# Gate products as steps of their own between attention steps, and a narrower last projection block, in a two-layer mixer trunk

## The chip, the cores and the metric

The kernel runs on one core of a Trainium2 chip. The metric is the device time of one execution in microseconds, as the median of several runs: 2291.08 us for the kernel before (three runs, 2291.03 to 2291.97). Names of engines: PE is TensorE, DVE is VectorE, ACT is ScalarE, POOL is GpSimd, SP is SyncE, whose queue issues the weight loads here. The granted clock of PE is given as a share of 2.4 GHz; it has two levels, 1.00 (2.4 GHz) and 0.50 (1.2 GHz), so a mean between them tells how a stretch was divided.

## The reference, cut to what matters

A decoder trunk of two layers, 256 tokens, width 1024. Each layer first mixes tokens and then runs a feed-forward part (dense in layer 0, eight experts in layer 1). The change concerns the token mixing alone:

```python
(nq, nkc, nvc, nks, nvs, nkw, nvw, ngate, rq, rk, rv, rg,
 fq, fk, fv, ff, mg) = jnp.split(h @ w_in, points, axis=-1)
o_nsa = native_sparse_attention(...)     # 3 kinds of scores (cmp, sel, win) x 2 groups
o_ret = retention(...)
o_fox = forgetting_attention(...)
gates = jax.nn.sigmoid(mg.astype(jnp.float32)).reshape(B, T, 3, D_MODEL)
merged = (gates[:, :, 0] * (o_nsa @ w_read_nsa)
          + gates[:, :, 1] * (o_ret @ w_read_ret)
          + gates[:, :, 2] * (o_fox @ w_read_fox))
return (merged @ w_out).astype(h.dtype)
```

The columns of w_in before mg are 4384 wide; mg is 3 x 1024 columns. The gates mg depend on h alone, not on any attention result.

## The kernel before

All weights pass through one pipeline. SP loads chunks of 1 MB (128 partitions x 2048 columns) into six buffers `raw`. Each chunk is used in two halves of 1024 columns: ACT copies a half to `w_hi` in a rounded type (line 1028), DVE subtracts to get the rest, `w_lo` (line 1341), and PE multiplies each tile three times (lines 568 to 570: hi with lo, lo with hi, hi with hi). There are four slots for split halves (`HL`), and ACT and DVE run three halves (`AHEAD`) ahead of PE: `use(n)` on these engines splits up to three halves past the chunks of the step, and a split waits until PE has used the half that stood in its slot. A chunk of 512 output columns for all 256 tokens takes 24 matmuls of 128x512 on PE.

The order of the mixing part is written out by hand in `STEPS` (line 182), and every engine walks this list in its own loop, each in order: SP to load, PE to multiply, ACT and DVE for their share of each step. The kinds of step are:

- `w j`: the block j of 512 columns of h @ w_in, two chunks, 48 matmuls; DVE copies the two token tiles from the accumulator to `proj`. Block 8 covers columns 4096 to 4608, of which 288 are used. In layer 0 the w steps also carry parts of the conditioning sums on DVE (`acc`, line 1357).
- `k i`: the parts of the compression; `k 1` multiplies 256-column weights against `win`.
- `a c`: transposes of q and k and the scores of call c, with copies by ACT and masks and maxima by DVE. `b c`: the values of call c, after ACT's exponentials. The nine calls (line 175) are cmp, sel, win, cmp, sel, win, ret, fox, fox, numbered 0 to 8. The exponentials of call c+1 stand on ACT in step b c.
- `f 0`: the forget gates. `o m`: transposes of the attention output m (0 nsa, 1 ret, 2 fox), split by ACT (`oT_hi`) and DVE (`oT_lo`).
- `m m half`: the merge of one output and one half of the width. PE multiplies two chunks of gate columns against h, then waits for `oT_ready` and multiplies one chunk of the read-out weights. ACT waits until the gate product is done and takes two sigmoids into `gate` (line 1221). DVE (`merge`, lines 1546 to 1561) waits for both and adds gate times read-out to `merged`.

After `w 7` the list before is: a 4, b 3, a 5, b 4, a 6, b 5, o 0, a 7, b 6, m 0 0, o 1, a 8, b 7, m 0 1, m 1 0, b 8, m 1 1, o 2, m 2 0, m 2 1. Accumulators are four banks `pA` taken in turn. In the ret call (a 6) ACT first takes a Silu over `rg` (line 1199), then copies the transposes. `evacuated` makes PE wait until its transposes have been copied out before it uses them.

Of the kernel before, what the change touches and what calls it, by code (L numbers as in the profile page):

```python
# [23 lines left out]
F32 = mybir.dt.float32  # L24
# [35 lines left out]
WBLK = 9  # L60
PROJ = WBLK * W
assert PROJ >= C_MG and WBLK % 3 == 0
FFB = FF // W
# [165 lines left out]
def build(nc, a, table, out):  # L229
    ctx = ExitStack()  # L230
    with ctx:
# [24 lines left out]
        h_lo = sb("h_lo", [P, KB, SEQ], F32R)  # L256
        rows = [sb(f"rows{i}", [P, P]) for i in range(DEPTH)]
        cols = sb("cols", [P, DEPTH, P])
# [37 lines left out]
        ret_st = sb("ret_st", [P, 20])  # L296
        o_part = sb("o_part", [P, HG * HD])
        end_work = here[0]

        y = sb("y", [P, TT, D], at=area + 4096)  # L300
# [127 lines left out]
        def _(sp):  # L428
            b = Books()

            def load(src, kb=CK):
                g = b.raw.take()
                slot = raw[b.raw.slot(g)]
                if g >= RAW or b.raw.loops:
                    sp.wait_ge(raw_done, b.raw.done(g - RAW, 2))
                sp.dma_start(slot[:, :].rearrange("p (k n) -> p k n", k=kb), src).then_inc(landed[b.raw.slot(g)], 16)

# [29 lines left out]

            def block8_sources(w, c0):
                return [(chunk_rows(w, k * CK * P, c0),) for k in range(2)]

# [10 lines left out]
            for l in range(DEPTH):  # L481
                for kind, *which in STEPS:
                    if kind == "w":
                        srcs = block8_sources(a["w_in"][l], which[0] * W)
                    elif (kind, which) == ("k", [1]):
                        srcs = [(chunk_rows(a[name][l], half * 8 * P, 0, CMP_HID, 8), 8)
                                for name in ("cmp_k_w1", "cmp_v_w1") for half in range(2)]
                    elif kind == "m":
                        m, half = which
                        srcs = block8_sources(a["w_in"][l], C_MG + m * D + half * W)  # L490
                        srcs.append((chunk_rows(a[("w_read_nsa", "w_read_ret", "w_read_fox")[m]][l], 0, half * W),))
# [55 lines left out]
        def _(pe):  # L547
# [240 lines left out]
            for l in range(DEPTH):  # L788
# [3 lines left out]
                for kind, *which in STEPS:  # L792
                    at = b.hl.n // 2
                    if kind == "w":
                        product([take_A(), take_A()], of(h_hi, h_lo) if which[0] != ORDER[0] else of_h(n_h[0] - 3), 2)
                    elif kind == "k":
                        compression(which[0], l)
                    elif kind == "f":
                        pe.wait_ge(ls_ready, l + 1)
                        dst = take_O()  # L800
                        ls = fox[:, 3, :].rearrange("p (t h) -> p t h", t=TT)
                        mm(dst[:, 0:8], tri, ls[:, 0, :])
                        mm(dst[:, 8:16], ones, ls[:, 0, :], True, False)
# [91 lines left out]
                else:  # L895
# [31 lines left out]
                    with rounds(pe, 0, items, {b.raw: 42, b.hl: 84, b.T: 22, b.O: 2, G: EFB, U: EFB, av: EFB, xv: 1}):  # L927
# [89 lines left out]
        def _(act):  # L1017
# [12 lines left out]
            def split_to(at):  # L1030

                while b.hl_in.n < min(at, b.end):
# [5 lines left out]
                    if h >= HL or b.hl_in.loops:  # L1038
                        act.wait_ge(half_used, b.hl_in.done(h - HL))
                    copy(w_hi[b.hl_in.slot(h)][:, :], raw[b.raw.slot(g)][:, i * HALF:(i + 1) * HALF]).then_inc(hi_ready, 1)  # L1040
                    for _ in range(i * BEHIND.get(h // 2, 0)):
# [132 lines left out]
            for l in range(DEPTH):  # L1174
# [4 lines left out]
                for at_step, (kind, *which) in enumerate(STEPS):  # L1179
# [28 lines left out]
                    elif kind == "o":  # L1208
                        m = which[0]
                        for q in range(2):  # L1210
                            pt, free = T_in()
                            copy(oT_hi[m][:, 2 * q:2 * q + 2, :], pt[:, :].rearrange("p (k n) -> p k n", k=2)).then_inc(oT_hi_ready, 1)
                    else:
                        v = use(2)
                        act.wait_ge(half_used, b.hl.done(v))
                        if n_m[0]:
                            act.wait_ge(g_used, n_m[0])
                        n_m[0] += 1
# [103 lines left out]
        def _(dve):  # L1322
# [9 lines left out]
            def split_to(at):  # L1332


                while b.hl_in.n < min(at, b.end):
# [209 lines left out]

            def merge(m, half):
                use(2)
                skip(b.A, 2)
                v = use(1)
                for t in range(TT):  # L1550
                    pa, free = A_in(v)
                    if t == 0:
                        dve.wait_ge(A_free[b.A.slot(b.A.n - 2)], b.A.before(b.A.n - 2) + 1)
                    dst = merged[t][:, half * W:(half + 1) * W]
# [8 lines left out]
            def values(c, l):  # L1563
# [39 lines left out]
                for t in range(TT):  # L1603
# [7 lines left out]
                    else:  # L1611
                        part = o_part[:, :].rearrange("p (h d) -> p h d", h=HG)
                        V.tensor_tensor(part, src, cf, ALU.mult).then_inc(free, 1)
# [9 lines left out]
            for l in range(DEPTH):  # L1623
# [12 lines left out]
                for kind, *which in STEPS:  # L1636
                    at = b.hl.n // 2
                    if kind == "w":
                        v = use(2)
                        for t in range(TT):  # L1640
                            src, free = A_in(v)
                            V.tensor_copy(proj[:, t, which[0] * W:(which[0] + 1) * W], src[:, :]).then_inc(free, 1)
                        dve.drain().then_inc(proj_ready, 1)
# [13 lines left out]
                    elif kind == "o":  # L1657
                        m = which[0]
                        for q in range(2):
# [228 lines left out]
```

## Time and profile before

| what | value |
|---|---|
| median of three runs | 2291.08 us |
| span of the profiled execution, first to last instruction | 2284.4 us |
| median less span | 6.7 us |
| PE busy | 2031.1 us, 89% of the span |
| DVE busy | 1671.6 us, 73% |
| ACT busy | 1237.7 us, 54% |
| chain that ended last, by engine | PE 78%, DVE 13%, ACT 4% |
| mean granted clock of PE | 0.925 |

How to read it: busy shares are means over a span with unlike stages. The mixing part of layer 0 runs from about 60 to 480 us, that of layer 1 from about 750 to 1110 us; the dense part lies between them and the experts fill the rest from 1170 us. Only the mixing parts are touched by the change, so they have to be read by themselves, in stretches that follow the steps. Times in the rows are microseconds from the start of the span; one execution was profiled.

### The profile page before, as it was taken

The page shows a single profiled execution, that of the slowest core. Times are in us where ns is not written, and L with a number is a line of the kernel's source. Part 1 is how long each engine was busy: PE and PEld are TensorE (multiplying, and loading weights), DVE is VectorE, ACT ScalarE, POOL GpSimd, SP SyncE. Part 2 cuts the span into 40 slices and gives each one's busy share as a digit, 9 for nine tenths or more (in the row PEclk, how much of TensorE's full clock was granted, in tenths as well). Part 3 has the DMA queues.
Part 4 walks back from the last instruction along what each step waited for, and adds up shares of the span by engine and source line. Part 5 has one row for each costly group of instructions (what it writes and reads, how often), then busy time and mean ns, then how long its engine had stood idle before and what let it go on. Part 6 is the DMA issues. An engine that isn't in the chain of part 4 may idle for free.

```text
span 2284.4 us, 27874 instructions
## 1 busy us (share of the span) xinstructions
PE 2031.1 (89%) x9132; PEld 1635.1 (72%) x9140; DVE 1671.6 (73%) x2024; ACT 1237.7 (54%) x1572; POOL 82.9 (4%) x133
## 2 busy tenths in 40 slices
PE   2778888989997889879969999999999999999996
PEld 2566776767776777667758778687777868778685
DVE  6986535566675664355669888787988979889787
ACT  1243335434342443354337677676777767687683
POOL 0320000000000320000000000000000000000000
PEclk9888759999998898699979999999999999999998
DMA  8975403536673452025429989797998979899793
GB/s 305 330 272 188 148 1 111 166 129 211 231 259 109 132 182 93 19 75 165 163 83 366 325 314 360 266 369 268 359 343 285 366 262 368 297 329 362 263 371 116
DMA packets 275177, 534.50 MB, mean 234 GB/s; under 512 B 10720, under 2 KB 21168, under 8 KB 274992
## 3 DMA queue, kind: packets, MB, share of 16 engines
q1 hardware_dynamic: 275120, 533.74, 66.9%
q8 instruction: 35, 0.57, 0.1%
q14 instruction: 22, 0.18, 0.0%
HBM read 532.66 MB, written 1.05 MB: 234 GB/s over the span
## 4 chain that ended last, share of the span: by engine, by line
PE 78%; DVE 13%; ACT 4%; issue 2%; DVEq 2%; DMA 0%; SPq 0%; ACTq 0%
PE pA L568 16%; PE pA L569 16%; PE pA L570 16%; PE pO L568 6%; PE pO L570 6%; PE pO L569 6%; PE pT L615 4%; DVE acc L1357 4%; PE pA L573 3%; DVE w_lo L1341 3%; PE pT L573 3%; PE pO L573 2%; ACT S L1130 1%; ACT PT L1028 1%; ACT w_hi L1028 1%
## 5 line engine op out<-in xcount | busy, mean ns | idle before, releaser
L1341 DVE TENSOR_TENSOR w_lo<-raw,w_hi 128x1024 fp32r<-128x1024 f32 x914 | 1099.4, 1234 | 335.2 <-ACT w_hi L1028 315.2
L1028 ACT ACTIVATE w_hi<-raw 128x1024 fp32r<-128x1024 f32 x914 | 958.0, 1062 | 526.0 <-PE pA L570 375.6
L568 PE MATMUL pA<-w_hi,x_lo 128*128 128x512 f32 x896 | 360.2, 402 | 2.8 <-DVE w_lo L1341 2.1
L569 PE MATMUL pA<-w_lo,x_hi 128*128 128x512 f32 x896 | 354.1, 395 | 0.0
L570 PE MATMUL pA<-w_hi,x_hi 128*128 128x512 f32 x896 | 354.1, 395 | 0.0
L568 PE MATMUL pA<-w_hi,h_lo 128*128 128x512 f32 (+1 forms) x736 | 306.2, 416 | 24.5 <-DVE w_lo L1341 24.5
L569 PE MATMUL pA<-w_lo,h_hi 128*128 128x512 f32 (+1 forms) x736 | 300.6, 408 | 0.0
L570 PE MATMUL pA<-w_hi,h_hi 128*128 128x512 f32 (+1 forms) x736 | 299.9, 407 | 0.0
L568 PE MATMUL pO<-w_hi,aT_lo 128*128 128x512 f32 x536 | 218.4, 408 | 18.7 <-DVE yacc L1720 8.2
L569 PE MATMUL pO<-w_lo,aT_hi 128*128 128x512 f32 x536 | 216.8, 404 | 0.0
L570 PE MATMUL pO<-w_hi,aT_hi 128*128 128x512 f32 x536 | 216.7, 404 | 0.0
L568 PEld LDWEIGHTS pA<-w_hi,x_lo 128*128 128x128 f32 x896 | 168.4, 188 | 46.5 <-DVE w_lo L1341 5.6
L570 PEld LDWEIGHTS pA<-w_hi,x_hi 128*128 128x128 f32 x896 | 168.3, 188 | 40.7
L569 PEld LDWEIGHTS pA<-w_lo,x_hi 128*128 128x128 f32 x896 | 168.5, 188 | 37.2
L568 PEld LDWEIGHTS pA<-w_hi,h_lo 128*128 128x128 f32 x736 | 148.2, 201 | 60.2 <-DVE w_lo L1341 27.3
L570 PEld LDWEIGHTS pA<-w_hi,h_hi 128*128 128x128 f32 x736 | 147.2, 200 | 34.8
L569 PEld LDWEIGHTS pA<-w_lo,h_hi 128*128 128x128 f32 x736 | 148.1, 201 | 32.5
L568 PEld LDWEIGHTS pO<-w_hi,aT_lo 128*128 128x128 f32 x536 | 103.8, 194 | 47.6 <-issue 9.9
L1357 DVE SCALAR_TENSOR_TENSOR acc<-raw,csilu,acc 128x512 f32<-128x512 f32 x168 | 131.7, 784 | 5.5
L570 PEld LDWEIGHTS pO<-w_hi,aT_hi 128*128 128x128 f32 x536 | 103.7, 193 | 25.4
L569 PEld LDWEIGHTS pO<-w_lo,aT_hi 128*128 128x128 f32 x536 | 103.8, 194 | 24.6
L1028 ACT ACTIVATE aT_hi<-pT 128x256 fp32r<-128x256 f32 (+1 forms) x123 | 43.8, 401 | 86.6 <-PE pT L615 86.6
(226 smaller groups left out, 1806.1 us busy)
## 6 DMA issues: line engine op xcount, KB each, us to landing
raw<-in_moe_w SPq DMA_DIRECT2D x336, 1024.0 KB, 6.1
raw<-in_w_in SPq DMA_DIRECT2D x60, 1024.0 KB, 5.1
raw<-in_ada_w SPq DMA_DIRECT2D x48, 1024.0 KB, 5.8
raw<-in_ffn_w SPq DMA_DIRECT2D x33, 1024.0 KB, 5.1
raw<-in_w_out SPq DMA_DIRECT2D x8, 1024.0 KB, 5.1
raw<-in_cmp_k_w SPq DMA_DIRECT2D x4, 1024.0 KB, 5.7
raw<-in_cmp_v_w SPq DMA_DIRECT2D x4, 1024.0 KB, 5.6
raw<-in_w_read_nsa SPq DMA_DIRECT2D x4, 1024.0 KB, 5.2
```

The lines of the kernel that those rows point to most:

```text
L568: nc.tensor.matmul(dst, xl, wh, start=first, stop=False, skip_group_check=True)
L569: nc.tensor.matmul(dst, xh, wl, start=False, stop=False, skip_group_check=True)
L570: return nc.tensor.matmul(dst, xh, wh, start=False, stop=last, skip_group_check=True)
L573: return nc.tensor.matmul(dst, lhsT, rhs, start=first, stop=last, skip_group_check=True)
L615: ins = nc.tensor.transpose(pt[0:m, i * width:i * width + n], src, ident[0:n, 0:n])
L1028: return nc.scalar.activation(dst, src, ACT.Copy)
L1130: ins = nc.scalar.activation(v, v, ACT.Exp, bias=st[:, 8 + t * HG + h:9 + t * HG + h], scale=SCALE, accum_out=st[:, 16 + t * HG + h:17 + t ...
L1341: V.tensor_tensor(w_lo[m][:, :], raw[s][:, i * HALF:(i + 1) * HALF], w_hi[m][:, :].bitcast(F32), ALU.subtract).then_inc(raw_done, 1)
L1357: ins = V.scalar_tensor_tensor(dst[:, :], src, sc, dst[:, :], ALU.mult, ALU.add)
```

## The change

- Each step `m m half` is split into a step `g m half` (gate product on PE, sigmoid on ACT, with a drain and a new semaphore `gate_ready`) and a step `r m half` (read-out product and merge; DVE waits for `gate_ready`). The new list sets g 0 0, g 1 0 and g 0 1 between the attention steps after `w 7`, and r 0 0 and r 0 1 after b 6.
- Gates are kept longer, so there are four slots of gate tiles (`gates`, `GATE_AT`); those of m = 0 lie where `merged` will be, two more are new, and a slot that is used again waits for its last merge (`g_used`).
- The last projection block loads, splits, multiplies and copies only its 288 used columns (`LASTW`); `half_width` gives its halves 576 columns.
- To make room, `zeros` shrinks to 128 columns and is read four times over as a matmul operand, `rows` and `o_part` share other room.

The diff, cut to its core:

```diff
-PROJ = WBLK * W
+PROJ = C_MG
+LASTW = PROJ - (WBLK - 1) * W
...
-         "a 3|b 2|w 7|a 4|b 3|a 5|b 4|a 6|b 5|o 0|a 7|b 6|m 0 0|o 1|a 8|b 7|m 0 1|m 1 0|b 8|m 1 1|o 2|m 2 0|m 2 1".split("|")]
+         "a 3|b 2|w 7|a 4|b 3|g 0 0|a 5|b 4|g 1 0|a 6|b 5|g 0 1|o 0|a 7|b 6|r 0 0|r 0 1|o 1|a 8|b 7|g 1 1|r 1 0|"
+         "b 8|g 2 0|r 1 1|g 2 1|o 2|r 2 0|r 2 1".split("|")]
...
+GATE_AT = {(0, 0): 0, (0, 1): 1, (1, 0): 2, (1, 1): 3, (2, 0): 2, (2, 1): 3}
...
+def half_width(h):
+
+    return 2 * LASTW if h // 2 in NARROW else HALF
...
-        gate = [sb(f"gate{t}", [P, W], at=area + t * PR + C_RQ * 4 + 4096) for t in range(TT)]
+        gates = [[sb(f"gate0{half}{t}", [P, W], at=area + t * PR + half * 4 * W) for t in range(TT)] for half in range(2)]
+        gates.append([sb(f"gate2{t}", [P, W]) for t in range(TT)])
+        gates.append([sb(f"gate3{t}", [P, W], at=area + t * PR + C_RQ * 4 + 4096) for t in range(TT)])
...
                     if kind == "w":
-                        product([take_A(), take_A()], of(h_hi, h_lo) if which[0] != ORDER[0] else of_h(n_h[0] - 3), 2)
+                        width = LASTW if which[0] == WBLK - 1 else W
+                        product([take_A()[:, 0:width], take_A()[:, 0:width]],
+                                of(h_hi, h_lo) if which[0] != ORDER[0] else of_h(n_h[0] - 3), 2, width=width)
...
+                    elif kind == "g":
+                        product([take_A(), take_A()], of(h_hi, h_lo), 2)
                     else:
                         m, half = which
-                        product([take_A(), take_A()], of(h_hi, h_lo), 2)
                         pe.wait_ge(oT_ready, 6 * l + 2 * m + 2)
                         product([take_A(), take_A()], of(oT_hi[m], oT_lo[m]), 1)
...
-                    else:
+                    elif kind == "g":
                         v = use(2)
                         act.wait_ge(half_used, b.hl.done(v))
...
-                            ins = nc.scalar.activation(gate[t][:, :], pA[b.A.slot(av)][:, :], ACT.Sigmoid)
-                            ins.then_inc(A_free[b.A.slot(av)], 1)
+                            act.wait_ge(half_used, b.hl.done(v))
+                            nc.scalar.activation(gates[slot][t][:, :], pA[b.A.slot(av)][:, :], ACT.Sigmoid).then_inc(A_free[b.A.slot(av)], 1)
+                        act.drain().then_inc(gate_ready, 1)
+                    else:
                         skip(b.A, 2)
                         use(1)
...
-            def merge(m, half):
-                use(2)
-                skip(b.A, 2)
+            def merge(l, m, half):
                 v = use(1)
+                dve.wait_ge(gate_ready, len(GATES) * l + GATES.index((m, half)) + 1)
+                gate = gates[GATE_AT[m, half]]
```

## Rows read from the trace of the kernel before

**Rows 1.** Stretches: from:to, length; busy us of PE, PEld, DVE, ACT, POOL; clock; DMA.

```profile
0.00:175.60 175.60, 103.56 (x479) 86.91 (x479) 148.60 (x202) 45.19 (x54) 36.51 (x45) 0.90 0.87 304
222.40:231.96 9.56, 7.62 (x56) 6.40 (x56) 7.10 (x15) 3.91 (x8) 0.00 (x0) 1.00 0.38 134
243.24:263.18 19.94, 14.16 (x69) 12.58 (x68) 6.89 (x15) 4.12 (x7) 0.00 (x0) 0.61 0.35 131
288.83:304.99 16.16, 14.27 (x56) 11.83 (x55) 5.87 (x12) 5.69 (x21) 0.00 (x0) 0.50 0.01 2
304.99:325.73 20.74, 17.65 (x69) 14.40 (x69) 4.15 (x9) 6.24 (x9) 0.00 (x0) 0.50 0.00 0
325.73:336.48 10.75, 8.16 (x41) 6.29 (x42) 3.70 (x8) 4.84 (x7) 2.08 (x12) 0.67 0.01 2
339.07:354.52 15.45, 8.65 (x40) 6.67 (x38) 10.63 (x34) 7.57 (x22) 0.00 (x0) 0.85 0.00 1
354.52:365.53 11.01, 11.01 (x37) 8.73 (x38) 5.80 (x5) 5.90 (x7) 0.00 (x0) 0.75 0.64 208
365.53:374.28 8.75, 6.06 (x41) 4.72 (x40) 4.13 (x8) 3.35 (x6) 0.00 (x0) 1.00 0.27 100
...
380.12:470.90 90.78, 89.31 (x406) 72.37 (x405) 48.94 (x50) 43.33 (x60) 0.00 (x0) 1.00 0.52 164
925.63:942.51 16.88, 14.05 (x55) 11.79 (x55) 6.21 (x13) 7.08 (x28) 0.00 (x0) 0.53 0.00 0
963.26:974.15 10.89, 8.30 (x41) 6.32 (x42) 3.69 (x8) 4.85 (x7) 2.08 (x12) 0.64 0.00 0
```

**Rows 2.** Timeline of PE around products: start, us, operation, count, [idle before].

```profile
207.85 0.77 PE L568 MATMUL pA<-w_hi,h_lo 128*128 128x512 f32 x1
...
221.59 0.95 PE L573 MATMUL pT<-tab,acc 128*128 128x1 f32 x8
...
354.52 0.79 PE L568 MATMUL pA<-w_hi,h_lo 128*128 128x512 f32 x1 [6.80 <-DVE w_lo L1341]
...
801.71 0.28 PE L568 MATMUL pA<-w_hi,win_lo 128*128 128x256 f32 x1
...
814.23 0.47 PE L568 MATMUL pA<-w_hi,h_lo 128*128 128x512 f32 x1
...
825.60 0.43 PE L615 MATMUL pT<-tab,hid 30*128 30x30 f32 x4
```

**Rows 3.** Timeline of PE in step a 3.

```profile
248.29 1.06 PE L615 MATMUL pT<-tab,proj 128*64 128x128 f32 x4 [3.63 <-DVE mod L1367]
```

**Rows 4.** Timeline of ACT: steps a 6, m 0 0, m 0 1.

```profile
304.96 1.28 ACT L1199 ACT_TABLE_LOAD   x1
...
306.26 1.06 ACT L1199 ACTIVATE proj<-proj 128x1024 f32<-128x1024 f32 x1
...
307.22 1.05 ACT L1028 ACTIVATE qT<-pT 64x512 f32<-64x512 f32 x2
...
352.17 3.88 ACT L1028 ACTIVATE w_hi<-raw 128x1024 fp32r<-128x1024 f32 x4
...
356.06 1.28 ACT L1221 ACT_TABLE_LOAD   x1
...
391.61 1.09 ACT L1221 ACTIVATE gate<-pA 128x512 f32<-128x512 f32 x2 [0.38 <-PE pA L570]
```

**Rows 5.** Timeline of PE and of DVE in step o 1.

```profile
365.53 1.03 PE L615 MATMUL pT<-tab,o_sb 128*128 128x128 f32 x8
...
368.12 0.69 DVE L1662 TENSOR_TENSOR oTr_lo<-pT,oTr_hi 128x512 fp32r<-128x512 f32 x1 [0.21 <-issue]
```

**Rows 6.** Groups of DVE by shape: count, busy us, mean ns, idle before.

```profile
L1341 DVE TENSOR_TENSOR w_lo<-raw,w_hi 128x1024 fp32r<-128x1024 f32 x914 | 1099.4, 1234 | 335.2 <-ACT w_hi L1028 315.2 <-issue 14.6 <-DVE cum L1542 0.5
...
L1642 DVE COPY proj<-pA 128x512 f32<-128x512 f32 x36 | 23.1, 684 | 3.8 <-PE pA L570 3.8
```

**Rows 7.** Page, costliest groups: PE's weight loads, mean ns after busy us.

```profile
L568 PEld LDWEIGHTS pA<-w_hi,x_lo 128*128 128x128 f32 x896 | 168.4, 188 | 46.5 <-DVE w_lo L1341 5.6
```

More of the change, by code:

```diff
@@ L60 @@
 WBLK = 9
-PROJ = WBLK * W
-assert PROJ >= C_MG and WBLK % 3 == 0
+PROJ = C_MG
+LASTW = PROJ - (WBLK - 1) * W
+assert 0 < LASTW < W and LASTW % 2 == 0 and WBLK % 3 == 0
 FFB = FF // W
@@ L183 @@
          "w 0|w 1|w 2|k 0|w 3|k 1|w 8|k 2|a 0|w 4|a 1|b 0|f 0|w 5|a 2|b 1|w 6|"
-         "a 3|b 2|w 7|a 4|b 3|a 5|b 4|a 6|b 5|o 0|a 7|b 6|m 0 0|o 1|a 8|b 7|m 0 1|m 1 0|b 8|m 1 1|o 2|m 2 0|m 2 1".split("|")]
+         "a 3|b 2|w 7|a 4|b 3|g 0 0|a 5|b 4|g 1 0|a 6|b 5|g 0 1|o 0|a 7|b 6|r 0 0|r 0 1|o 1|a 8|b 7|g 1 1|r 1 0|"
+         "b 8|g 2 0|r 1 1|g 2 1|o 2|r 2 0|r 2 1".split("|")]
 STEPS = [(s[0], *map(int, s[1:])) for s in STEPS]
 ORDER = [s[1] for s in STEPS if s[0] == "w"]
+GATES = [s[1:] for s in STEPS if s[0] == "g"]
+READS = [s[1:] for s in STEPS if s[0] == "r"]
+assert sorted(GATES) == sorted(READS) and READS[:2] == [(0, 0), (0, 1)]
+GATE_AT = {(0, 0): 0, (0, 1): 1, (1, 0): 2, (1, 1): 3, (2, 0): 2, (2, 1): 3}
 assert sorted(ORDER) == list(range(WBLK))
@@ L206, with chunks_of @@
 DENSE_CHUNKS = 6 * FFB + 3
+def chunks_of(kind):
+    return {"w": 2, "g": 2, "r": 1}.get(kind[0], 4 if kind == ("k", 1) else 0)
+NARROW = [l * (MIX_CHUNKS + DENSE_CHUNKS) + sum(chunks_of(s) for s in STEPS[:STEPS.index(("w", WBLK - 1))]) + i
+          for l in range(DEPTH) for i in range(2)]
+def half_width(h):
+    return 2 * LASTW if h // 2 in NARROW else HALF
 BEHIND = dict(enumerate(BEHIND_MIX + [0] * (3 * 3 * 2 + 4 + 4) + list(BEHIND_DENSE) * (FFB // 2)))
@@ L256, in build @@
         h_lo = sb("h_lo", [P, KB, SEQ], F32R)
-        rows = [sb(f"rows{i}", [P, P]) for i in range(DEPTH)]
         cols = sb("cols", [P, DEPTH, P])
@@ L296, in build @@
         ret_st = sb("ret_st", [P, 20])
-        o_part = sb("o_part", [P, HG * HD])
+        o_part = tmp[:, 0:HG * HD]
         end_work = here[0]
+        rows = [sb(f"rows{i}", [P, P], at=work + i * 4 * P) for i in range(DEPTH)]
         y = sb("y", [P, TT, D], at=area + 4096)
@@ L402, in build @@
         oT_ready = sem("oT_ready")
+        gate_ready = sem("gate_ready")
         g_used = sem("g_used")
@@ L466, in ada_source, with block8_sources @@
                 return chunk_rows(a["ada_w"][l], at % 2 * CK * P, at // 2 * W)
-            def block8_sources(w, c0):
-                return [(chunk_rows(w, k * CK * P, c0),) for k in range(2)]
+            def block8_sources(w, c0, width=W):
+                return [(chunk_rows(w, k * CK * P, c0, width),) for k in range(2)]
             sp.dma_start(x[:, :, :], a["x"][0].rearrange("(t p) d -> p t d", p=P)).then_inc(x_in, 16)
@@ L483, in _ @@
                     if kind == "w":
-                        srcs = block8_sources(a["w_in"][l], which[0] * W)
+                        srcs = block8_sources(a["w_in"][l], which[0] * W, LASTW if which[0] == WBLK - 1 else W)
                     elif (kind, which) == ("k", [1]):
@@ L487, in _ @@
                                 for name in ("cmp_k_w1", "cmp_v_w1") for half in range(2)]
-                    elif kind == "m":
+                    elif kind == "g":
                         m, half = which
                         srcs = block8_sources(a["w_in"][l], C_MG + m * D + half * W)
-                        srcs.append((chunk_rows(a[("w_read_nsa", "w_read_ret", "w_read_fox")[m]][l], 0, half * W),))
+                    elif kind == "r":
+                        m, half = which
+                        srcs = [(chunk_rows(a[("w_read_nsa", "w_read_ret", "w_read_fox")[m]][l], 0, half * W),)]
                     else:
@@ L1039, in split_to @@
                         act.wait_ge(half_used, b.hl_in.done(h - HL))
-                    copy(w_hi[b.hl_in.slot(h)][:, :], raw[b.raw.slot(g)][:, i * HALF:(i + 1) * HALF]).then_inc(hi_ready, 1)
+                    n = half_width(h)
+                    copy(w_hi[b.hl_in.slot(h)][:, 0:n], raw[b.raw.slot(g)][:, i * n:(i + 1) * n]).then_inc(hi_ready, 1)
                     for _ in range(i * BEHIND.get(h // 2, 0)):
@@ L1212, in _ @@
                             copy(oT_hi[m][:, 2 * q:2 * q + 2, :], pt[:, :].rearrange("p (k n) -> p k n", k=2)).then_inc(oT_hi_ready, 1)
-                    else:
+                    elif kind == "g":
                         v = use(2)
                         act.wait_ge(half_used, b.hl.done(v))
-                        if n_m[0]:
-                            act.wait_ge(g_used, n_m[0])
-                        n_m[0] += 1
+                        slot = GATE_AT[tuple(which)]
+                        before = [READS.index(g) for g in GATES[:GATES.index(tuple(which))] if GATE_AT[g] == slot]
+                        if before:
+                            act.wait_ge(g_used, len(READS) * l + max(before) + 1)
                         for t in range(TT):
                             av = b.A.take()
-                            ins = nc.scalar.activation(gate[t][:, :], pA[b.A.slot(av)][:, :], ACT.Sigmoid)
-                            ins.then_inc(A_free[b.A.slot(av)], 1)
+                            act.wait_ge(half_used, b.hl.done(v))
+                            nc.scalar.activation(gates[slot][t][:, :], pA[b.A.slot(av)][:, :], ACT.Sigmoid).then_inc(A_free[b.A.slot(av)], 1)
+                        act.drain().then_inc(gate_ready, 1)
+                    else:
                         skip(b.A, 2)
@@ L1611, in values @@
                     else:
-                        part = o_part[:, :].rearrange("p (h d) -> p h d", h=HG)
+                        part = o_part.rearrange("p (h d) -> p h d", h=HG)
                         V.tensor_tensor(part, src, cf, ALU.mult).then_inc(free, 1)
@@ L1641, in _ @@
                             src, free = A_in(v)
-                            V.tensor_copy(proj[:, t, which[0] * W:(which[0] + 1) * W], src[:, :]).then_inc(free, 1)
+                            n = LASTW if which[0] == WBLK - 1 else W
+                            V.tensor_copy(proj[:, t, which[0] * W:which[0] * W + n], src[:, 0:n]).then_inc(free, 1)
                         dve.drain().then_inc(proj_ready, 1)
@@ L1664, in _ @@
                             dve.drain().then_inc(free, 1)
+                    elif kind == "g":
+                        use(2)
+                        skip(b.A, 2)
                     else:
-                        merge(*which)
+                        merge(l, *which)
                     for n in ada_blocks(at, b.hl.n // 2):
```

14 lines of the change are left out of this document (7 added, 7 removed).

## The prediction

> **What bounds the kernel now.** I read the page first: TensorE (PE) has by far the largest share of busy time and of the chain that ended last, VectorE (DVE) the next. That mean hides three regimes, so I cut the two mixing layers into stretches by step and read busy time and granted clock of each (clock 1.00 is 2.4 GHz, 0.50 is 1.2 GHz) [rows 1]. Until 175.6 us DVE sets the pace (148.6 of 175.6 us busy): it splits weights and sums the conditioning. From 380 us the products run back to back, PE busy 89.3 of 90.8 us. Between them lie the attention steps without products, 276.6 to 339.1 us in layer 0 and 918.3 to 976.8 in layer 1. The reader should see there that PE is not short of work: it is busy 14.27 of 16.16 us in steps a 5 and b 4, but at clock 0.50. The same kind of pair between two products (a 2, b 1) took 9.56 us at clock 1.00 [rows 1]. So the cost of this stretch is the clock more than waiting, and the question is what the change does to the clock. The one long wait is in step m 0 0: PE stands 6.80 us for the fourth half of the weights [rows 2], because ScalarE (ACT) starts splitting it only at 352.17, behind the exponentials of fox [rows 4].
>
> **Narrow block w 8.** Each of its four halves shrinks from 1024 to 576 columns. In layer 0 DVE is the bound there. A subtraction of 1024 columns takes 1234 ns and a copy of 512 takes 684 [rows 6], 1.07 ns a column between them, so 576 columns take about 750: 4 x 0.48 = 1.9 us; the two copies lose 224 columns each, 0.48 us. Together 2.4 us (between 0, if a later wait absorbs it, and 2.4). In layer 1 PE is continuous there: 96 matmuls of 256 columns took 814.23 - 801.71 = 12.52 us, 0.130 each, and the 48 of w 8 took 825.60 - 814.23 = 11.37, 0.237 each [rows 2]. The line through both gives 0.144 at 288 columns: 6.9 us, a gain of 4.5. Bounds: 2.3 if the weight load's 188 ns [rows 7] becomes the pace, 5.0 if time goes with columns. I take 4.5, since 256 columns already ran below 188 ns. Sum: 6.9 us gained.
>
> **Gate steps, what stays.** The number of matmuls, splits and sigmoids is the same; g 0 0, g 1 0 and g 0 1 move up, with their six loads on SP's queue, into stretches where DMA share is 0.00 to 0.02 [rows 1]; nothing later waits for these loads earlier than before. Their splits, four on ACT and four on DVE each, run beside 11.4 us of product. POOL's queue waits only for projections and transposes and passes nothing. The added gate_ready wait in front of a merge on DVE is for a sigmoid at least one product old; the merge and the next splits stand behind it, and PE would wait for those. Behind ACT's own wait for the end of a gate product stand the copies of the next step, which are priced below. The wait of 6.80 us stays: after b 6 PE meets three ready halves (r 0 0 and half of r 0 1 instead of three quarters of the gate product), and the fourth is still queued on ACT behind the same exponentials. Steps o 1 and a 8 keep their 8.75 us [rows 1], and b 7 its time.
>
> **Gate steps, what changes, per layer.**
> a 5 and b 4 now follow a product and should run like a 2 and b 1: 9.56 us, plus what the sigmoid adds. It starts about 0.2 us after the product, lasts 1.09 [rows 4] and stands ahead of the copy of kT; about 0.4 of it passes under PE's own transposes: +1.0. From 16.16 (layer 0) and 16.88 (layer 1) to 10.6: -5.6 and -6.3 [rows 1].
> a 6 and b 5 (20.74 us): on ACT now stand sigmoid 1.1, table load 1.28 and Silu 1.06 ahead of the first copy [rows 4], so PE does its first two transposes (1.0) and then idles until 0.2 + 1.1 + 1.3 + 1.1 + 0.5 (one of the copies, 1.05 for two) = 4.2 us after the product, about 3.2. The nearest row is PE's 3.63 us wait at 248 [rows 3]; its stretch, from 243.24, went to clock 0.61 [rows 1]. So I take the clock to fall and the rest to stay cold; the sigmoid's wait is mostly paid back by the first transposes being warm: +0.5.
> o 0 and a 7: 10.75 and 10.89 become like o 1 and a 8 (8.75), plus 0.35 for the sigmoid ahead of the copy: -1.65 and -1.8 [rows 1].
> A product that starts cold took 221.59 - 207.85 = 13.74 us against 11.37 warm: 2.37 more [rows 2]. That falls on g 0 0 (in layer 0; in layer 1 a 4 and b 3 before it are warm, and the cold stretch begins at 925.63 [rows 1]) and on g 0 1 in both: +4.75 and +2.37.
> r 2 0 now comes straight after o 2, whose transposed halves the gate product used to cover. Sigmoid, two copies, two subtractions: from transposes to the end of the second subtraction o 1 took 368.81 - 365.53 = 3.3 us behind merges of similar length [rows 5]; I take 3.85 behind the sigmoid, less the 1.03 of transposes paid anyway: +2.8. A cold start of r 2 0 is likely after that, +2.4. Together 5.2 (bounds 2.3 to 5.2).
> Layer 0: -5.6 + 0.5 - 1.65 + 4.75 + 5.2 = +3.2. Layer 1: -6.3 + 0.5 - 1.8 + 2.4 + 5.2 = 0.0.
>
> **Sum.** -6.9 + 3.2 + 0.0 = -3.7 us. The profiled span is 2284.4, 6.7 under the median 2291.08; the terms are differences and carry over: 2287.4 us. The zero operand, the shared o_part and the moved rows cost nothing: they reuse room whose last reader is on the same engine or long done.
>
> **Table loads, row against rule.** By function sets each layer switches tables eight times instead of six: Sigmoid now alternates with Exp. The trace shows a load of 1.28 us that starts the moment the split before it ends (352.17 + 3.88, then 356.06) and is over before the product it waits for [rows 4]; so the added ones cost nothing here. The Trainium skill ("ScalarE: Activation LUTs", section "What ACT_TABLE_LOAD costs") speaks against this change: it puts a switch at about 2.66 us with its drain and advises grouping by set. By it, with every added switch on the path, an estimate would be 2 x 2 x 2.66 = 10.6 us lost; no drain shows in these rows.
>
> **Rivals.**
> 1. The clock holds through a 6 (faster). Against it speaks the fall after 3.63 us of waiting [rows 1, 3]; for it that two transposes run first. Each layer gains 16.16 - 9.56 = 6.6 and one cold start, 9.0: 2278.4 for one layer, 2269 for both.
> 2. The clock does not come back after the 6.80 us wait (slower). Before, the cold fourth half was followed by 24 matmuls with the read-out, and the stretch reached clock 0.75 on average [rows 1]; now only 12 cold matmuls stand there and then transposes. If a 8 begins its scores at clock 0.50, o 1 to b 7 lose about 6.6 and g 1 1 starts cold, 9.0 us a layer: 2296.4, or 2305 for both. It decides from the point where the clock is still 0.50 at the end of r 0 1.
> 3. The narrow block does not pay: the weight load sets PE's pace and layer 0 waits elsewhere: 2.2 + 2.4 lost of the gain, 2292.0.
> 4. The added table switches stand on the path: four at 1.28 us [rows 4], 5.1 us, 2292.5. This is the case that the Trainium skill warns of in the section named above.
>
> **How the numbers follow.** Forecast 0.53, rival 1 0.15, rival 2 0.17, rival 3 0.10, rival 4 0.05. About 0.2%, 4.6 us, is what a measurement of this kernel can tell from no change. The forecast's own terms (the cold starts of 2.4, the wait at o 2, the 4.5) spread it by some 5 us around -3.7, so it is within 0.2% with 0.53, faster with 0.42, slower with 0.05. Faster: 0.22 + 0.15 = 0.37; slower: 0.03 + 0.17 + part of rivals 3 and 4, 0.22; within: 0.41. Range 2278 to 2299: from rival 1 in one layer to a little past rival 2 in one. The forecast alone would be 2281 to 2292.
>
> **What would show it.** In the changed profile: w 8 at about 0.144 us a matmul; a 5 and b 4 in some 10.6 us at clock 1.00; a wait near 3 us in a 6 and the clock at 0.50 behind it; the 6.8 us wait inside r 0 1; 2.8 us between o 2 and r 2 0. The forecast is wrong if the clock in a 6 or a 8 goes the other way, or if ACT is late with a fourth half in g 1 0 (behind the exponentials of step b 4), which I put at nothing because the product after b 7 stood behind the same and ran unbroken [rows 1]; without that cover it would be a wait of the size in m 0 0, 6.8 us.

## The result, and the profile after

The changed kernel takes 2303.47 us in the median of six runs (2300.12 to 2305.86), beside 2291.52 for six runs of the kernel before (2284.98 to 2296.22). The ratio estimated from the runs of both is 1.0063, 95% interval 1.0049 to 1.0078; the two medians alone give 1.0052. It is slower by some 0.5 to 0.6%, where the forecast was 2287.4 and no measurable change, and it lies beyond the range. The profiled execution is the slowest of the six; its span is 2304.1 us beside 2284.4, 19.7 more, so its differences are larger than those of the medians.

The kernel before was run again beside each group of experiments, with medians of 2287.15 us (narrow block alone, old order, early load), 2291.19 (one gate step moved, sigmoid twice, filled waits) and 2288.10 (the last two kernels). A ratio below is to the kernel before of the same group, and kernels of different groups are compared by these ratios and not by their times.

First the stretches. A row gives start and end, length, the busy time of PE, PEld, DVE, ACT and POOL, the granted clock of PE, and the load on the DMA engines. These two rows of the kernel before run from the end of w 7 to the end of the last read-out product, layer 0 and layer 1:

```profile
276.61:471.03 194.42, 173.22 (x797) 140.38 (x795) 95.99 (x147) 85.51 (x155) 4.16 (x24) 0.84 0.30 98
918.43:1108.99 190.56, 168.37 (x780) 136.53 (x778) 95.68 (x145) 85.29 (x155) 4.17 (x24) 0.86 0.30 97
```

The same view of the changed kernel: the two whole stretches, then of layer 0 a 5 with b 4, g 1 0, a 6 with b 5, g 0 1, o 0 with a 7, then b 7 and g 1 1, and last a 5 with b 4 of layer 1 (the row ahead of b 7 is o 1 with a 8):

```profile
274.65:486.67 212.02, 180.28 (x797) 146.18 (x795) 95.73 (x147) 88.41 (x157) 4.16 (x24) 0.82 0.27 89
926.41:1128.80 202.39, 171.13 (x781) 138.41 (x779) 95.49 (x145) 88.19 (x157) 4.17 (x24) 0.86 0.28 91
...
301.07:316.91 15.84, 11.63 (x55) 9.85 (x54) 5.34 (x11) 8.01 (x19) 0.00 (x0) 0.68 0.09 32
316.91:329.77 12.86, 12.86 (x50) 10.23 (x50) 5.75 (x6) 5.55 (x10) 0.00 (x0) 0.86 0.38 121
329.77:353.02 23.25, 16.54 (x70) 13.89 (x68) 3.30 (x7) 9.59 (x13) 0.00 (x0) 0.59 0.06 24
353.02:366.53 13.51, 13.51 (x51) 10.73 (x51) 5.75 (x6) 3.18 (x3) 0.00 (x0) 0.82 0.39 116
366.53:377.89 11.36, 7.14 (x42) 5.51 (x40) 2.85 (x6) 7.11 (x10) 2.08 (x12) 0.85 0.13 49
...
400.18:409.20 9.02, 6.09 (x42) 4.72 (x41) 4.60 (x9) 3.35 (x6) 0.00 (x0) 1.00 0.39 125
409.20:418.76 9.56, 8.14 (x38) 7.37 (x36) 3.26 (x7) 5.30 (x20) 0.00 (x0) 0.50 0.01 2
418.76:431.87 13.11, 13.11 (x51) 10.47 (x51) 5.33 (x5) 4.11 (x4) 0.00 (x0) 0.85 0.38 118
...
946.73:962.78 16.05, 11.84 (x54) 9.97 (x53) 5.34 (x11) 8.01 (x19) 0.00 (x0) 0.66 0.08 30
```

The two stretches grew by 17.60 and 11.83 us, 29.4 together; all else gained 9.7 (29.4 - 19.7). Length less PE's busy time is PE's idle time: 21.20 to 31.74 in layer 0 and 22.19 to 31.26 in layer 1. So 19.6 of the 29.4 us are waits, and the other 9.8 are the same matmuls run at a lower clock. a 5 with b 4 barely got shorter (16.16 before [rows 1], 15.84 now), and at clock 0.68, not 1.00.

The timeline shows the waits. A row gives start, duration, engine, line, operation, tiles, and in brackets the idle time before it with what released it. ACT of the changed kernel, at the ends of g 0 0 and g 1 0 (1058 is the copy line, 1254 the gate sigmoid, 1230 the Silu of a 6):

```profile
301.31 1.28 ACT L1254 ACT_TABLE_LOAD   x1 [1.72 <-PE pA L596]
302.60 1.09 ACT L1254 ACTIVATE gate<-pA 128x512 f32<-128x512 f32 x2
303.80 0.38 ACT L1058 ACTIVATE kT<-pT 64x256 f32<-64x256 f32 x1
...
330.01 1.28 ACT L1254 ACT_TABLE_LOAD   x1 [1.72 <-PE pA L596]
331.31 1.09 ACT L1254 ACTIVATE gate<-pA 128x512 f32<-128x512 f32 x2
332.49 1.28 ACT L1230 ACT_TABLE_LOAD   x1
333.78 1.06 ACT L1230 ACTIVATE proj<-proj 128x1024 f32<-128x1024 f32 x1
334.75 1.05 ACT L1058 ACTIVATE qT<-pT 64x512 f32<-64x512 f32 x2
```

Here the table load itself starts only behind a wait of 1.72 us for the product. In the kernel before, the load started at 356.06, as soon as the split ahead of it was over [rows 4], and the activation alone waited:

```profile
360.04 1.09 ACT L1221 ACTIVATE gate<-pA 128x512 f32<-128x512 f32 x2 [2.70 <-PE pA L570]
```

In the changed kernel PE stands for it, in a 5 and in a 6:

```profile
304.23 3.13 PE L599 MATMUL pA<-kT,qT 64*128 64x128 f32 x16 [2.79 <-ACT kT L1058]
...
335.37 1.92 PE L641 MATMUL pT<-tab,proj 128*64 128x128 f32 x8 [4.57 <-ACT qT L1058]
```

### The profile page after: what moved, and what is told of

It reads as the page before. It is cut to its first block, busy times and chain, and to the rows that moved or that the text cites. A ratio compares the mean times of both kernels' runs of the same rounds, so it can differ in the third digit from the quotient of the medians.

```text
span 2304.1 us, 27899 instructions
## 1 busy us (share of the span) xinstructions
PE 2027.5 (88%) x9140; PEld 1633.1 (71%) x9140; DVE 1666.5 (72%) x2024; ACT 1240.7 (54%) x1576; POOL 81.8 (4%) x133
## 4 chain that ended last, share of the span: by engine, by line
PE 77%; DVE 13%; ACT 4%; issue 2%; DVEq 2%; DMA 0%; ACTq 0%; SPq 0%
PE pA L594 16%; PE pA L595 16%; PE pA L596 16%; PE pO L594 6%; PE pO L596 5%; PE pO L595 5%; PE pT L641 4%; DVE acc L1392 4%; DVE w_lo L1376 3%; PE pA L599 3%; PE pT L599 3%; PE pO L599 3%; ACT PT L1058 1%; ACT S L1161 1%; ACT w_hi L1058 1%
## 5 line engine op out<-in xcount | busy, mean ns | idle before, releaser
L1376 DVE TENSOR_TENSOR w_lo<-raw,w_hi 128x1024 fp32r<-128x1024 f32 (+1 forms) x914 | 1095.9, 1230 | 337.8 <-ACT w_hi L1058 317.1
L1058 ACT ACTIVATE w_hi<-raw 128x1024 fp32r<-128x1024 f32 (+1 forms) x914 | 955.0, 1058 | 554.7 <-PE pA L596 404.2
L594 PE MATMUL pA<-w_hi,h_lo 128*128 128x512 f32 (+2 forms) x736 | 304.8, 414 | 10.7 <-DVE w_lo L1376 10.7
L595 PE MATMUL pA<-w_lo,h_hi 128*128 128x512 f32 (+2 forms) x736 | 299.2, 407 | 0.0
L596 PE MATMUL pA<-w_hi,h_hi 128*128 128x512 f32 (+2 forms) x736 | 297.4, 404 | 0.0
```

What stands on the lines that cost most here:

```text
L594: nc.tensor.matmul(dst, xl, wh, start=first, stop=False, skip_group_check=True)
L595: nc.tensor.matmul(dst, xh, wl, start=False, stop=False, skip_group_check=True)
L596: return nc.tensor.matmul(dst, xh, wh, start=False, stop=last, skip_group_check=True)
L1058: return nc.scalar.activation(dst, src, ACT.Copy)
L1376: V.tensor_tensor(w_lo[m][:, 0:n], raw[s][:, i * n:(i + 1) * n], w_hi[m][:, 0:n].bitcast(F32), ALU.subtract).then_inc(raw_done, 1)
```

## The experiments

**Theory and rivals.** The changed code has the wait for the end of the gate product twice: once ahead of the loop over the two token tiles, and once in it. In the built program the first of the two is an instruction of its own, which only waits and stands ahead of the table load; in the kernel before, the one wait sits on the activation. ACT's instructions there, with the semaphore that each waits for:

```
before (first merge):   L1221 ACT_TABLE_LOAD
                        L1221 ACTIVATE gate0_90<-pA 128x512 [waits half_used]
changed (g 0 0):        EVENT_SEMAPHORE [waits half_used]
                        L1254 ACT_TABLE_LOAD
                        L1254 ACTIVATE gate000_88<-pA 128x512 [waits half_used]
```

Theory: the doubled wait holds the load back, the load adds 1.28 us to PE's wait behind each moved gate product, and that wait lowers the clock of what follows. Rivals: only the 1.28 us count; the load costs nothing; the moving itself is the loss, whatever the load does.

**The table load let go early.** The change without the first of the two waits:

```
 v = use(2)
-act.wait_ge(half_used, b.hl.done(v))
 slot = GATE_AT[tuple(which)]
```

> The changed kernel without the first of its two equal waits for the end of a gate product (the second stands in the loop over the two halves of rows and still holds the sigmoid), so that the table load can run before the product ends. Theory A, the load stands on the path and its idle time also fells the clock: a 5's idle time goes from 2.79 to about 1.5 us, the clock holds through a 5 and b 4, and each layer gains 3 x 1.28 = 3.8 us and some 7 us of cold work: 10 us a layer, about 2283 us. Theory B, the load stands on the path but the clock falls anyway from the waits that the moved sigmoids make: 7.7 us for both layers, about 2296 us. Theory C, the load costs nothing here (as forecast): 2303 us, unchanged.

Measured: 2286.42 us (12 runs, 2279.41 to 2298.16), ratio 0.9997 to the kernel before, 0.9979 to 1.0016; the changed kernel had 1.0063. ACT at the end of g 0 0, and then the stretches (both whole ones; a 5 with b 4 of layer 0; a 5 with b 4 of layer 1):

```profile
297.87 1.28 ACT L1253 ACT_TABLE_LOAD   x1
299.54 1.08 ACT L1253 ACTIVATE gate<-pA 128x512 f32<-128x512 f32 x2 [0.38 <-PE pA L596]
300.74 0.38 ACT L1058 ACTIVATE kT<-pT 64x256 f32<-64x256 f32 x1
```

```profile
274.48:475.80 201.32, 173.57 (x797) 140.57 (x795) 95.91 (x147) 88.43 (x157) 4.18 (x24) 0.86 0.28 93
916.30:1111.42 195.12, 167.26 (x781) 135.67 (x779) 95.51 (x145) 88.22 (x157) 4.19 (x24) 0.88 0.29 95
...
299.34:314.11 14.77, 11.90 (x56) 9.99 (x54) 5.34 (x11) 6.73 (x18) 0.00 (x0) 0.64 0.09 36
936.54:947.07 10.53, 7.61 (x55) 6.39 (x54) 5.34 (x11) 4.99 (x10) 0.00 (x0) 1.00 0.13 50
```

The load is over before the product, as in the kernel before. Against the changed kernel the two stretches lose 10.70 and 7.27 us, 18.0 together: idle time falls by 7.4 (six loads of 1.28 are 7.7), and busy time by 10.6. One doubled line therefore cost 18 us between the two profiles (17 between the medians, some 15 by the ratios), more of it by the clock than by waiting. Theory A holds, with one exception: in layer 0 the clock fell in a 5 and b 4 all the same, after the same idle time of 1.45 us that it survived in layer 1.

**More time on ACT without a table load.** From the early load, each sigmoid done twice:

```
+nc.scalar.activation(gates[slot][t][:, :], pA[b.A.slot(av)][:, :], ACT.Sigmoid)
+act.drain()
 nc.scalar.activation(gates[slot][t][:, :], pA[b.A.slot(av)][:, :], ACT.Sigmoid).then_inc(A_free[b.A.slot(av)], 1)
```

> The kernel with the early table load, each sigmoid of a gate step done twice with a drain between, so that the ACT time behind a gate product grows by about what the exposed table load took (1.1 to 1.4 us) without a table load in that place. If any ACT time there counts, by the idle time that it gives PE: a 5 idles 2.6 to 2.8 us, its clock falls in both layers, and the time comes back to about the changed kernel's, some 15 us over the early load's (2301 us). If the table load does harm other than by its time: only the six added sigmoid times, 2286 + 7 = 2293 us.

Measured: 2306.24 us, ratio 1.0064 (1.0044 to 1.0083), the same as the changed kernel. PE in a 5, and the stretch of a 5 with b 4, in layer 0:

```profile
305.62 3.45 PE L599 MATMUL pA<-kT,qT 64*128 64x128 f32 x16 [2.79 <-ACT kT L1058]
```

```profile
302.45:318.30 15.85, 11.64 (x54) 9.71 (x52) 5.34 (x11) 7.61 (x18) 0.00 (x0) 0.67 0.09 34
```

The idle time is 2.79 us again, and the stretch 15.85 us at 0.67 beside 15.84 at 0.68. In this place it is the length of PE's wait that counts, not that a table is loaded.

**The narrow block alone.** The kernel before with only the edits of width, in load, split, product and copy:

```
-PROJ = WBLK * W
+PROJ = C_MG
+LASTW = PROJ - (WBLK - 1) * W
 ...
+    return {"w": 2, "m": 3}.get(kind[0], 4 if kind == ("k", 1) else 0)
```

> The kernel before with block w 8 at its 288 columns and nothing else changed: the merges stay whole and where they were. Forecast's term: -2.4 us in layer 0 and -4.5 us in layer 1, so -6.9 us, 0.997 of before. What the changed kernel's trace shows: layer 0 keeps only 1.96 us of it by the end of w 7 (a wait of 5.25 us ahead of a 0 takes the rest), layer 1 gains 4.9 us in w 8 and 1.2 us in the cold start of w 3, some -8 us. Rival (the weight load sets the pace, layer 0 waits elsewhere): -2.3 us, which could not be told from no change.

Measured: 2277.47 us, ratio 0.9953 (0.9937 to 0.9969), 9.7 us under the 2287.15 of the kernel before. The block itself is best seen in the changed kernel: DVE in layer 0, then PE's wait ahead of a 0, then w 8 of layer 1:

```profile
161.66 0.76 DVE L1376 TENSOR_TENSOR w_lo<-raw,w_hi 128x576 fp32r<-128x576 f32 x1
...
172.58 0.81 DVE L1676 COPY proj<-pA 128x288 f32<-128x288 f32 x2
```

```profile
174.03 1.92 PE L641 MATMUL pT<-tab,proj 128*64 128x128 f32 x8 [5.25 <-DVE vc L1563]
```

```profile
828.85:835.36 6.51, 6.51 (x51) 6.35 (x50) 6.21 (x6) 4.25 (x5) 2.18 (x2) 1.00 1.00 373
```

In layer 0 PE finishes w 8 in 6.55 us (159.38 to 165.93) and stands 5.25 us for DVE ahead of a 0: the gain is DVE's, 1.57 us at a 0 (175.60 to 174.03) and 1.96 at the end of w 7. In layer 1 it is PE's, 6.51 instead of 11.37 us.

**The split in the old order.** The changed kernel with each gate step set directly ahead of its read-out step:

```
-"a 3|b 2|w 7|a 4|b 3|g 0 0|a 5|b 4|g 1 0|a 6|b 5|g 0 1|o 0|a 7|b 6|r 0 0|r 0 1|o 1|a 8|b 7|g 1 1|r 1 0|"
+"a 3|b 2|w 7|a 4|b 3|a 5|b 4|a 6|b 5|o 0|a 7|b 6|g 0 0|r 0 0|o 1|a 8|b 7|g 0 1|r 0 1|g 1 0|r 1 0|"
 ...
```

> The changed kernel with the gate steps set back directly ahead of their reads, so that only the order of steps differs from it. If moving the gate products among the attention steps is what costs, all of the loss goes and only the narrow block's gain stays: some 8 us under before, about 2283 us. If the split itself costs (the sigmoid's table load behind the product, the added wait of the merge, the shared o_part), it stays near before or above: each sigmoid's load of 1.28 us is then followed by a read-out product of 5.7 us, so by the trace it should cost nothing.

Measured: 2278.35 us, ratio 0.9967 (0.9954 to 0.9979), close to the narrow block alone. The doubled wait is in this kernel too, but a read-out product stands behind it. So neither the split nor the doubled wait costs anything measurable in the old order: the loss takes the moving and the doubled wait together. The moving has a price of its own as well: with the early load the new order has a ratio of 0.9997, the old order 0.9967, some 7 us less, with intervals that just touch.

**One gate step moved, with the early load.** First g 0 0 alone, then g 1 0 alone, against the old order (the steps from a 4 to r 1 0; each in a kernel of its own):

```
 ...
-"a 4|b 3|a 5|b 4|a 6|b 5|o 0|a 7|b 6|g 0 0|r 0 0|o 1|a 8|b 7|g 0 1|r 0 1|g 1 0|r 1 0|"
+"a 4|b 3|g 0 0|a 5|b 4|a 6|b 5|o 0|a 7|b 6|r 0 0|o 1|a 8|b 7|g 0 1|r 0 1|g 1 0|r 1 0|"
+"a 4|b 3|a 5|b 4|g 1 0|a 6|b 5|o 0|a 7|b 6|g 0 0|r 0 0|o 1|a 8|b 7|g 0 1|r 0 1|r 1 0|"
 ...
```

> The early table load, and of the gate steps only g 0 0 moved ahead of a 5; the others stand directly ahead of their reads. Forecast's terms for this move, against the split in the old order (2278 us): a 5 and b 4 from 16.2 and 16.9 to 10.6 us, a cold start of g 0 0 in layer 0 of 2.4: -9.5 us, 2269 us. From the trace of the early load, where a 5 and b 4 ran warm in layer 1 alone: -6 us, 2272 us. Rival: the gain is given back behind b 6, where the wait of 6.8 us no longer has three quarters of a gate product ahead of it: 2278 us or more.

Measured: 2296.31 us, ratio 1.0021 (1.0002 to 1.0039), some 12 us over the old order by the ratios, instead of 6 to 9.5 under it. Stretches: a 5 with b 4 and a 6 with b 5 in layer 0, a 5 with b 4 in layer 1. Then PE in a 6, o 1 and a 8, and ACT ahead of that wait in a 6:

```profile
299.77:310.32 10.55, 7.63 (x55) 6.42 (x54) 5.34 (x11) 5.02 (x10) 0.00 (x0) 1.00 0.13 50
310.32:332.46 22.14, 15.11 (x64) 12.47 (x63) 4.15 (x9) 9.30 (x23) 0.00 (x0) 0.61 0.00 1
934.50:945.07 10.57, 7.65 (x56) 6.43 (x55) 5.34 (x11) 5.03 (x10) 0.00 (x0) 1.00 0.14 54
```

```profile
316.25 1.92 PE L641 MATMUL pT<-tab,proj 128*64 128x128 f32 x8 [4.88 <-ACT qT L1058]
...
361.32 1.09 PE L641 MATMUL pT<-tab,o_sb 128*128 128x128 f32 x8 [2.90 <-DVEq L1616]
368.94 1.89 PE L641 MATMUL pT<-tab,q_aug 128*66 128x128 f32 x8 [6.53 <-DVEq L1697]
```

```profile
313.16 0.19 ACT L1161 ACTIVATION_READ_ACCUMULATOR S<-S,stat 128x1 f32 x1
313.36 1.28 ACT L1230 ACT_TABLE_LOAD   x1
314.65 1.06 ACT L1230 ACTIVATE proj<-proj 128x1024 f32<-128x1024 f32 x1
315.62 1.05 ACT L1058 ACTIVATE qT<-pT 64x512 f32<-64x512 f32 x2
```

The gain in a 5 and b 4 is there to a tenth of a microsecond, at clock 1.00 in both layers. But a faster PE reaches a 6 while ACT is still at the exponentials of b 4, the table load and the Silu: its wait, 0.94 us in the kernel before, is 4.88, and behind it the clock is low (0.61 over a 6 and b 5). Behind b 6, the wait of 6.80 us has become two, 2.90 and 6.53, since only 24 matmuls stand ahead of o 1. The rival of that expectation holds behind b 6; the wait in a 6 stood in neither theory.

> The early table load, and of the gate steps only g 1 0 moved ahead of a 6; the others stand directly ahead of their reads. Forecast's terms for this move: a wait of some 3.2 us in a 6 behind sigmoid, table load and Silu, the steps stay cold, g 1 0 starts cold behind the cold b 4 (2.4 us a layer); +3 us a layer against the split in the old order, 2284 us. Rival: the product brings the clock back and a 6 and b 5 run warm, 8 us less a layer: about 2265 us.

Measured: 2290.05 us, ratio 1.0002 (0.9989 to 1.0015), 8 us over the old order by the ratios; 6 were expected, and the rival's gain of 13 is out. The cause is not shown: of the 11.0 us between the two profiled spans (2286.9 and 2275.9) the two stretches behind w 7 hold only 2.3 (196.50 and 193.46 us, beside 194.65 and 193.04 in the old order), and 6.65 lie between these stretches (444.81 us beside 438.16), where both kernels have the same steps.

**PE kept busy in its waits.** From the early load, matmuls that nobody reads, written to the accumulator bank that is taken next:

```
+def fill(n, turn, free, banks):
+    v = turn.n
+    if turn.loops or turn.before(v):
+        pe.wait_ge(free[turn.slot(v)], turn.before(v))
+    for _ in range(n):
+        mm(banks[turn.slot(v)][:, :].rearrange("p (k n) -> p k n", k=2), h_hi[:, 0, 0:P], h_hi[:, 0:2, :])
 ...
 heads_T(C_RQ, 0, HG)
+fill_A(11)
 heads_T(C_RK, 0, HG)
```

> The kernel with the early table load, plus matmuls of 512 columns whose results nobody reads, put into PE's waits (4 in a 5, 11 in a 6, 6 ahead of the turns of a 7 and of a 8, 24 ahead of the last half of r 0 1, 10 ahead of r 2 0); they are sized to end within the waits at the full clock. Theory A, idle PE time is what fells the clock: the clock stays at 1.00 and each layer loses its cold work, by the trace of the kernel with the early load 4.2 us in a 5 and b 4 and 1.3 in g 1 0 (layer 0), some 8 in a 6 and b 5, 1.2 in g 0 1, 0.9 in a 7 (both), 4.2 in a 8 and b 7 and 1.8 in g 1 1 (layer 1), 1.5 in r 2 0 (layer 0): about 30 us in all, 2256 us. Theory B, the clock falls from what the attention steps themselves are, whatever stands in the waits: no gain, and the added matmuls lengthen the cold stretches by a few us, 2288 us or more.

Measured: 2264.9 us, ratio 0.9885 (0.9867 to 0.9903). Layer 0, a 5 with b 4 and a 6 with b 5; then a 8 with b 7:

```profile
298.63:309.17 10.54, 8.55 (x60) 7.08 (x58) 5.34 (x11) 5.00 (x10) 0.00 (x0) 1.00 0.14 53
320.45:335.23 14.78, 11.89 (x81) 9.91 (x79) 3.30 (x7) 8.08 (x12) 0.00 (x0) 1.00 0.10 40
380.78:399.51 18.73, 16.26 (x69) 13.44 (x69) 5.54 (x10) 7.65 (x24) 0.00 (x0) 0.55 0.06 21
```

The work is that of the early load and ACT is no faster, yet a 6 with b 5 takes 14.78 us at clock 1.00; with the early load alone the same steps took 21.91:

```profile
326.72:348.63 21.91, 16.54 (x70) 13.88 (x68) 3.29 (x7) 8.30 (x12) 0.00 (x0) 0.59 0.06 24
```

So with the waits filled the clock did not fall in these steps, and Theory A holds for them. a 8 and b 7, with a wait of 1.73 us left ahead of them, ran at 0.55. The kernel is 26 us under the kernel before, where the expectation of 2256 us would have been 35; how much of the difference is a 8 and b 7 is not shown, since the profiled execution (2272.28 us) is the slowest of the four.

With more of them, up to every wait for a copy:

```
 turned([s[:, h * P:(h + 1) * P] for h in range(HG)], P)
+if c >= 4:
+    fill_O(2)
 evacuated(b.T, T_free, 1)
```

> The kernel with filled waits, with 2 or 3 further unread matmuls in each wait for a copy from a 4 on, 12 ahead of the turns of a 8 and 30 ahead of the last half of r 0 1. What was still cold there was a 8, b 7 and the start of g 1 1 in both layers. If the clock now holds through them: 4 us for a 8 and b 7 and 1.6 for g 1 1 in each layer, 11 us less, about 2254 us. If the fall there is not due to the waits, or the added matmuls cost what they give: 2265 us or more.

Measured: 2254.2 us, ratio 0.9849 (0.9828 to 0.9871), as expected. a 8 with b 7 now takes 12.01 us at clock 1.00 in both layers.

**Whether the moved steps are needed.** The narrow block alone, old order, with such matmuls (`fill_A`, `fill_O` as above) in the waits from a 4 to a 8, and ahead of the late half of m 0 0:

```
-product([take_A(), take_A()], of(h_hi, h_lo), 2)
+product([take_A(), take_A()], of(h_hi, h_lo), 2, last_fill=28 if (m, half) == (0, 0) else 0)
```

> The kernel with the narrow block alone (merges whole, old order), plus matmuls whose results nobody reads in the waits of PE from a 4 to a 8: 2 or 3 in each wait for a copy, 4 in a 6 and ahead of o 0, 3 and 6 ahead of the turns of a 7 and a 8, 28 ahead of the late half of m 0 0. It asks whether the moved gate steps are needed once PE is kept busy by other means. Theory A, busy PE is enough: a 5 and b 4 go from 16 to about 10.5 us, a 6 and b 5 from 20.7 to 13 or, if ACT's exponentials of b 4 then become the wait (as in the kernel with g 0 0 alone moved, 4.88 us), to 17: 9 to 13 us less a layer, 2255 to 2263 us. Theory B, without a product the clock falls in spite of them: no gain over 2278 us, or a loss, since each added matmul is twice as long at the lower clock.

Measured: 2252.07 us (2250.68 to 2253.69), ratio 0.9839 (0.9820 to 0.9859): the fastest here, level with the moved and filled one. Its stretch from w 7 to the last read-out product in layer 0, then a 5 with b 4 and a 6 with b 5 in layer 0, and a 6 with b 5 in layer 1:

```profile
274.84:457.00 182.16, 175.83 (x873) 141.71 (x872) 95.53 (x147) 85.00 (x155) 4.16 (x24) 0.95 0.31 103
284.71:299.56 14.85, 14.85 (x62) 11.96 (x62) 5.86 (x12) 4.84 (x18) 0.00 (x0) 0.59 0.01 2
299.56:315.90 16.34, 13.51 (x83) 10.74 (x82) 4.14 (x9) 7.76 (x17) 0.00 (x0) 0.90 0.00 1
...
919.54:933.91 14.37, 12.15 (x83) 9.82 (x82) 4.14 (x9) 7.00 (x13) 0.00 (x0) 1.00 0.00 1
```

194.42 us have become 182.16, with the gate products where they always were, so the moving is not needed for the total. But the clock does not hold everywhere, and in a 5 and b 4 Theory A fails: they took 14.85 us at clock 0.59 in layer 0, with PE busy all the time, and 15.90 us at 0.57 in layer 1. In the moved and filled kernel the same steps, behind a gate product, took 10.54 us at 1.00. So what the moving gives in a 5 and b 4 was not had by unread matmuls alone, and idle PE time is not the only thing that goes with a low clock here. The kernel without the moving has two unread matmuls in a 5 where the other has four, and no product ahead; which of the two kept the clock low was not tried.

## Why the prediction was wrong, point by point

- **The step that failed** is "the added ones cost nothing" under the table loads. It rested on a row of the kernel before, where the load runs ahead of the product's end [rows 4], and did not ask which instruction carries the wait in the changed code. Rival 4 named the place, with a chance of 0.05 and a price of 5.1 us for four loads. It was six loads (the four added ones and two that had been hidden before), 7.4 us of idle time, and 10.6 more by the clock that fell behind the longer waits. The Trainium skill ("ScalarE: Activation LUTs", section "What ACT_TABLE_LOAD costs") gives about 1.28 us for the load and 2.66 us for a switch with its drain. The trace agrees with the first: 1.28, and the sigmoid starts 1.29 us after the start of the load (301.31 to 302.60); it shows no second 1.38 us there. So the price in the Trainium skill was right in its direction, and the larger figure was not what made the loss. (The advice to group by set, which the prediction puts in that section, stands in another section of the same page of the Trainium skill, "Table sets: the hidden batching unit".)
- **With the load let go early**, the total comes out near the forecast: 0.7 us under before, interval 4.8 under to 3.7 over, beside a forecast of 3.7 under. Its waits were right: 1.45 us in a 5 (some 1.5 follow from its terms), 3.23 in a 6 (3.2), 2.77 ahead of r 2 0 (2.8), 6.81 in r 0 1 (6.8). In the changed kernel a 5 has 2.79 and a 6 4.57. That the totals agree is partly luck, though. The narrow block gave 9.7 us instead of 6.9, and in the profiles the two stretches behind w 7 are 6.90 and 4.56 us longer than before, where the forecast had 3.2 and 0.0. What it had wrong there is the clock: a 5 with b 4 of layer 0 took 14.77 us instead of 10.6, and g 0 0 of layer 1, forecast warm, started cold and took 12.87 us.
- **Narrow block**: right, a little undersized. 9.7 us measured, 6.9 forecast. The subtraction took 0.76 us (0.75), w 8 of layer 1 gained 4.86 (4.5; 0.134 us a matmul instead of 0.144), and the next product, w 4 behind a 0, which starts cold, gained 1.2 that were not in the sum (14.06 to 12.85 us; the expectation of the narrow block calls it w 3). Layer 0 gave 1.96 of 2.4. Rival 3 is out.
- **a 5 and b 4**: the mechanism was right (10.53, 10.55 and 10.57 us where the clock held, 10.6 forecast), but the margin was not seen. With 1.45 us of wait the clock held in one layer and fell in the other (in both layers it held with g 0 0 alone moved, after the same wait); with 2.79 it fell in both, and g 1 0, forecast warm, started cold (12.86 us).
- **a 6 and b 5** stayed cold, as forecast; 23.25 us instead of 21.24, 1.3 of the 2.0 by the load. Rival 1, the faster way, did not come by itself; the filled waits show that it was there to be had.
- **Behind the wait of 6.80 us**, rival 2 came in layer 0 alone: b 7 took 9.56 us at clock 0.50 instead of 5.84 (374.28 to 380.12 [rows 1]), and g 1 1 13.11. Its deciding point was wrong. In the last half of r 0 1 a matmul lasts 0.63 us up to 398.23 and 0.40 from 399.01 on, so the clock was back before its end; o 1 and a 8 ran at 1.00, and it fell again with b 7. In layer 1 that half ran at 0.63 us a matmul to its end, and b 7 kept clock 1.00, again the other way.
- **What the forecast left out** shows in the kernel with g 0 0 alone moved: ACT's exponentials of b 4 are hidden only while PE is slow. The gain of 5.6 us in a 5 and b 4 came, and 3.9 of it went to the wait that took its place in a 6 (4.88 less 0.94).

With the narrow block at 512 columns, the tiles of the split exceed the room of SBUF by 480 bytes a partition, so the split was not tried without it.

## What to carry to other kernels

Before a table load is costed at nothing, look for the instruction that carries the wait: here one wait on the activation itself left the load free, and a second one ahead of it, for the same event, held the load back. Price a wait by the granted clock of the stretch behind it as well, since here 7.4 us of added waiting cost 18 in the profiles. A product moved between two steps helped the clock of a 5 and b 4, but it put its own evacuation on the queue that the next step needs; unread matmuls in the waits gave the same total without the moving (2252 us with the old order, 2254 with the new), though not the same clock in those two steps.

## What the runs showed of the hardware

- The same wait has two outcomes. In the kernel with the early load PE idled 1.45 us in a 5 in both layers, and the granted clock of a 5 with b 4 was 0.64 in one and 1.00 in the other. Its 12 runs spread over 19 us, and time went with the mean granted clock (0.930 at 2279.41 us, 0.923 at 2298.16). The kernel with filled waits and the old order spread over 3 us. What decides between the two outcomes is left open.
- PE without idle time in its rows stayed at the lower clock: in the narrow block with filled waits PE was busy for 14.85 of 14.85 us in a 5 and b 4 of layer 0, at 0.59.
- Matmuls of 288 columns follow each other every 0.134 us (6.44 us for the 48 of w 8 in layer 1 of the narrow block alone), though one weight load lasts 0.188 [rows 7]: the loads overlap.
